# A last product turned from feature-major to token-major, with the output written token by token

**Profiler page.** One profiled execution on the slowest core, in us unless ns is written; L12 is line 12 of the kernel. 1 busy time (PEld: TensorE's weight loads), 2 busy tenths in 40 slices (PEclk: granted clock), 3 DMA queues, 4 the chain that ended last, 5 costly groups with the idle time before them and its releaser, 6 DMA issues.

```text
span 1947.5 us, 25644 instructions
## 1 busy us (share of the span) xinstructions
PE 1879.4 (97%) x8718; PEld 1524.6 (78%) x8718; DVE 831.5 (43%) x1343; ACT 474.1 (24%) x852; POOL 1314.6 (68%) x1281
## 2 busy tenths in 40 slices
PE   7999999999989999999999999899999999999997
PEld 6778888877768788888888767697876778888885
DVE  5156763268853422233057554644364172222002
ACT  3011111146641111111042244243323231111000
POOL 6666667767757777776687876372772677777764
PEclk9999999999989999999999999999999999999998
DMA  4222223232212322322233111000321212222321
GB/s 176 88 85 86 88 98 137 89 117 86 75 65 97 110 106 86 108 110 90 85 110 114 65 44 65 23 23 1 130 109 44 86 50 101 90 104 97 116 89 43
DMA packets 24545, 169.82 MB, mean 87 GB/s; under 512 B 2720, under 2 KB 2848, under 8 KB 6432
## 3 DMA queue, kind: packets, MB, share of 16 engines
q1 hardware_dynamic: 22896, 159.92, 23.0%
q10 hardware_dynamic: 1584, 9.05, 1.3%
HBM read 166.86 MB, written 2.10 MB: 87 GB/s over the span
## 4 chain that ended last, share of the span: by engine, by line
PE 91%; DVE 5%; ACT 2%; issue 1%; POOL 1%; DMA 0%; POOLq 0%; ACTq 0%; DVEq 0%
PE bank L383 22%; PE bank L384 21%; PE bank L385 21%; PE bank L421 2%; PE bank L423 2%; PE bank L422 2%; PE bank L1374 1%; PE bank L1376 1%; PE bank L1375 1%; PE bank L2003 1%; PE bank L1612 1%; PE bank L762 1%; PE bank L1586 1%; PE bank L1989 1%; PE bank L631 1%
## 5 line engine op out<-in xcount | busy, mean ns | idle before, releaser
L301 POOL TENSOR_TENSOR weights_lo<-raw_weights,weights_hi 128x512 fp32r<-128x512 f32 (+3 forms) x592 | 813.0, 1373 | 55.9 <-ACT weights_hi L318 7.5
L299 POOL TENSOR_SCALAR weights_hi<-raw_weights 128x512 fp32r<-128x512 f32 (+4 forms) x568 | 384.7, 677 | 461.9 <-PE bank L385 324.3
L383 PE MATMUL bank<-x_hi,weights_hi 128*128 128x512 f32 x1264 | 501.5, 397 | 0.2
L384 PE MATMUL bank<-x_hi,weights_lo 128*128 128x512 f32 x1264 | 492.4, 390 | 0.0
L385 PE MATMUL bank<-x_lo,weights_hi 128*128 128x512 f32 x1264 | 492.4, 390 | 0.0
L383 PEld LDWEIGHTS bank<-x_hi,weights_hi 128*128 128x128 f32 x1264 | 237.7, 188 | 53.5 <-issue 4.8
L384 PEld LDWEIGHTS bank<-x_hi,weights_lo 128*128 128x128 f32 x1264 | 237.7, 188 | 52.4 <-issue 4.1
L385 PEld LDWEIGHTS bank<-x_lo,weights_hi 128*128 128x128 f32 x1264 | 237.5, 188 | 49.8
L383 PE MATMUL bank<-ffn_y_hi,weights_hi 128*128 128x512 f32 x352 | 137.5, 391 | 1.6 <-DVE temps L1000 1.6
L385 PE MATMUL bank<-ffn_y_lo,weights_hi 128*128 128x512 f32 x352 | 137.0, 389 | 0.0
L384 PE MATMUL bank<-ffn_y_hi,weights_lo 128*128 128x512 f32 x352 | 137.0, 389 | 0.0
(11 more groups left out here) (417 smaller groups left out, 3052.8 us busy)
## 6 DMA issues: line engine op xcount, KB each, us to landing
raw_weights<-in_ffn_up SPq DMA_DIRECT2D x44, 1024.0 KB, 4.7
raw_weights<-in_ffn_down SPq DMA_DIRECT2D x16, 1408.0 KB, 5.8
raw_weights<-in_a_ug SPq DMA_DIRECT2D x16, 1024.0 KB, 4.7
raw_weights<-in_b_in SPq DMA_DIRECT2D x12, 1024.0 KB, 4.8
raw_weights<-in_a_out SPq DMA_DIRECT2D x8, 1024.0 KB, 4.7
raw_weights<-in_a_v SPq DMA_DIRECT2D x7, 1024.0 KB, 4.7
raw_weights<-in_b_out SPq DMA_DIRECT2D x8, 768.0 KB, 4.2
raw_weights<-in_gdn_qkv SPq DMA_DIRECT2D x6, 1024.0 KB, 4.8
```

The lines of the kernel that those rows point to most:

```text
L299: nc.gpsimd.tensor_scalar(hi, raw, 1.0, 0.0, ALU.mult, ALU.add).then_inc(S("units_hi"), 1)
L301: nc.gpsimd.tensor_tensor(lo, raw, hi.bitcast(F32), ALU.subtract).then_inc(units_ready, 1)
L383: nc.tensor.matmul(ps, wh, xh[:, k, :], start=k == 0, stop=False)
L384: nc.tensor.matmul(ps, wl, xh[:, k, :], start=False, stop=False)
```

**Starting point.**

| what | measured |
|---|---|
| PE, PEld busy, share of the span | 97%, 78% |
| POOL, DVE, ACT busy | 68%, 43%, 24% |
| 1850 to 1900 us: TensorE instructions, granted clock | 222 in 50.00 us, 1.00 |
| 1925 to 1948 us: PE busy, granted clock | 7.96 us, 0.63 |
| last phase, VectorE's steps for the inverse root | 12, from 1931.07 to 1933.44 us |
| last store's issue to landing, median of eight | 2.0 us, 256 KB each |

**Task.**

```python
def rms_norm_2(x, gain):
    xf = x.astype(jnp.float32)
    y = xf * lax.rsqrt(jnp.mean(xf * xf, axis=-1, keepdims=True) + EPS)
    return (y * gain.astype(jnp.float32)).astype(x.dtype)

def swiglu(x, w_gate, w_up, w_down):
    return (jax.nn.silu(x @ w_gate) * (x @ w_up)) @ w_down

# the end of the second block, and of the program
f = swiglu(rms_norm_2(h, ffn2_pre_norm[l]), ffn2_w_gate[l], ffn2_w_up[l], ffn2_w_down[l])
h = h + FFN_RESIDUAL_WEIGHT * rms_norm_2(f, ffn2_post_norm[l])   # the weight is 0.5
return h
```

**Modification.** The weights of the last product are laid out for it anew: in two halves of 512 output features, 44 units of 128 x 512 in 11 rounds. The hidden activations are now the stationary operand, a tile of 128 tokens at a time, and the weights the moving one. A bank holds 128 tokens by 512 features; half 0 is in banks 0 to 3, and half 1 in banks 4 to 7. Up to the last round a unit is used for all four token tiles. The last round waits for its four units together and then goes token tile by token tile. The squares are summed along the row by ScalarE's accumulator, so a token's sum and inverse root are one column for each tile, and the products with ones, the diagonal and the spread fall away. VectorE multiplies each bank with the gain (for which a broadcast transfer is new) and turns the residual into token-major form by 128 transposes of 32 x 32 blocks in rows of four. ScalarE, VectorE and GpSimd share the rest, and eight stores of the same size write a token-major output.

```diff
...
-    Phase("ffn2_up", 22, 16), Phase("ffn2_down", 8, 22),
+    Phase("ffn2_up", 22, 16), Phase("ffn2_down", 11, 16),
...
+    if ph.rounds % 2:
+        body(ph.rounds - 1, 0, ph.rounds // 2)
...
+        PFD = PH["ffn2_down"]
+        HALVES, WIDE = 2, 512
+        OT = place("out_tokens", 32, [TOK, HALVES, WIDE])
+        XT = place("residual_turned", 16, [KD, TOK, P])
+        GAINS = T[:, 4:6, :]
+        HALF0_SUMS, HALF1_SUMS, BASES, FINAL = SC[:, 64:68], SC[:, 68:72], SC[:, 72:76], SM[:, 0:4]
+        SCALED_BY_ACT = ((1, 0), (1, 1), (2, 1))
+        def final_bank(i, h):
+            return PS[4 * h + i]
+        def gained(i, h):
+            return OT[:, i, h, :] if (i, h) in SCALED_BY_ACT or (i, h) == (3, 1) else final_bank(i, h)
+        def residual_turned(i, h):
+            return XT[:, 4 * h:4 * h + 4, i, :]
+        def by_tile(ap):
+            return ap.rearrange("p (k f) -> p k f", f=P)
+        def half_done(i, h):
+            return PFD.used(5, 1) if h == 0 else PFD.used(PFD.rounds - 1, i)
+        def pe_final_down(pe):
+            def products(u, i):
+                h, k = divmod(u, KF)
+                j = u % 4
+                tok = tile_of(i)
+                wh = WH[:, SLOT[j]:SLOT[j] + 4, :].rearrange("p t n -> p (t n)")
+                wl = WL[:, SLOT[j]:SLOT[j] + 4, :].rearrange("p t n -> p (t n)")
+                bank = final_bank(i, h)
+                nc.tensor.matmul(bank, Y_H[:, k, tok], wh, start=k == 0, stop=False)
+                nc.tensor.matmul(bank, Y_H[:, k, tok], wl, start=False, stop=False)
+                return nc.tensor.matmul(bank, Y_L[:, k, tok], wh, start=False, stop=k == KF - 1)
+            last_round = 4 * (PFD.rounds - 1)
+            pe.wait_ge(*due("ffn2_tu", PH["ffn2_up"].rounds))
+            for u in range(last_round):
+                if u < KF:
+                    pe.wait_ge(*due("ffn2_yl", u + 1))
+                pe.wait_ge(units_ready, PFD.used(u // 4, u % 4))
+                for i in range(TOK):
+                    last = products(u, i)
+                last.then_inc(units_used, 1)
+            pe.wait_ge(units_ready, PFD.used(PFD.rounds - 1, 3))
+            for i in range(TOK):
+                for u in range(last_round, HALVES * KF):
+                    last = products(u, i)
+                last.then_inc(units_used, 1)
+        def act_final_gains(act):
+            act.dma_start(GAINS.rearrange("p a n -> p (a n)"), dram["last_gain"].partition_broadcast(P)).then_inc(S("gains_in"), 16)
+        def act_final_down(act):
+            def square(i, h):
+                act.wait_ge(units_used, half_done(i, h))
+                sums = HALF1_SUMS if h else HALF0_SUMS
+                if h:
+                    act.wait_ge(*due("f2_sq", i + 1))
+                nc.scalar.activation(T[:, i, :], final_bank(i, h), ACT.Square, accum_out=sums[:, i:i + 1]).then_inc(S("f2_sq"), 1)
+            def scale(i, h, nth_gained, nth_columns):
+                act.wait_ge(*due("f2_added", nth_gained))
+                act.wait_ge(*due("f2_diag", nth_columns))
+                nc.scalar.activation(OT[:, i, h, :], OT[:, i, h, :], ACT.Copy, scale=FINAL[:, i:i + 1]).then_inc(S("f2_rb"), 1)
+            for i in range(TOK):
+                square(i, 0)
+            for i in range(3):
+                square(i, 1)
+            scale(1, 0, 2, 2)
+            scale(1, 1, 6, 2)
+            square(3, 1)
+            act.wait_ge(*due("f2_sq", 2 * TOK))
+            nc.scalar.activation(OT[:, 3, 1, :], final_bank(3, 1), ACT.Copy, scale=0.5).then_inc(S("f2_rb"), 1)
+            scale(2, 1, 7, 3)
+        def dve_final_down(dve, step):
+            for k in range(KD):
+                for fq in range(4):
+                    for tq in range(4):
+                        src = X[32 * fq:32 * fq + 32, k, :].rearrange("p (i t) -> p i t", t=P)[:, :, 32 * tq:32 * tq + 32]
+                        last = nc.vector.transpose(XT[32 * tq:32 * tq + 32, k, :, 32 * fq:32 * fq + 32], src)
+            last.then_inc(S("f2_diag"), 1)
+            def gain(i, h):
+                dve.wait_ge(units_used, half_done(i, h))
+                dve.wait_ge(*due("f2_sq", TOK * h + i + 1))
+                nc.vector.scalar_tensor_tensor(out=gained(i, h), in0=final_bank(i, h), scalar=0.5, in1=GAINS[:, h, :], op0=ALU.mult, op1=ALU.mult).then_inc(S("f2_added"), 1)
+            def columns(at):
+                pair = slice(at, at + 2)
+                dve.wait_ge(*due("f2_sq", TOK + at + 2))
+                x = PS[1][:, 96:98]
+                step(nc.vector.scalar_tensor_tensor(out=x, in0=HALF1_SUMS[:, pair], scalar=1.0 / D, in1=BASES[:, pair], op0=ALU.mult, op1=ALU.add))
+                inverse_root(step, FINAL[:, pair], x, (PS[1][:, 128:130], SC[:, 0:2], SC[:, 32:34]))
+                dve.sem_inc(S("f2_diag"), 1)
+            def finish(i, h, nth_gained):
+                dve.wait_ge(*(due("f2_added", nth_gained) if nth_gained else due("pool_scaled", 2 * len(POOL_TILES) + 1)))
+                nc.vector.scalar_tensor_tensor(out=by_tile(OT[:, i, h, :]), in0=by_tile(gained(i, h)), scalar=FINAL[:, i:i + 1], in1=residual_turned(i, h), op0=ALU.mult, op1=ALU.add).then_inc(S("f2_x"), 1)
+            dve.wait_ge(*due("gains_in", 16))
+            for i in range(TOK):
+                gain(i, 0)
+            dve.wait_ge(*due("f2_sq", TOK))
+            step(nc.vector.tensor_scalar(BASES, HALF0_SUMS, 1.0 / D, RMS_EPS, ALU.mult, ALU.add))
+            gain(0, 1)
+            gain(1, 1)
+            dve.wait_ge(*due("f2_added", 2))
+            columns(0)
+            gain(2, 1)
+            dve.wait_ge(*due("f2_diag", 2))
+            finish(0, 0, 1)
+            finish(0, 1, 5)
+            columns(2)
+            dve.wait_ge(*due("f2_diag", 3))
+            finish(3, 0, 4)
+            finish(3, 1, None)
+            finish(2, 0, 3)
+        def pool_final_down(pool):
+            def add_residual(i, h, nth_scaled):
+                pool.wait_ge(*due("f2_rb", nth_scaled))
+                nc.gpsimd.tensor_tensor(by_tile(OT[:, i, h, :]), by_tile(OT[:, i, h, :]), residual_turned(i, h), ALU.add).then_inc(S("pool_x"), 1)
+            pool.wait_ge(*due("f2_diag", 1))
+            add_residual(1, 0, 1)
+            add_residual(1, 1, 2)
+            pool.wait_ge(*due("f2_rb", 3))
+            pool.wait_ge(*due("gains_in", 16))
+            nc.gpsimd.tensor_tensor(OT[:, 3, 1, :], OT[:, 3, 1, :], GAINS[:, 1, :], ALU.mult).then_inc(S("pool_scaled"), 1)
+            add_residual(2, 1, 4)
+        def sp_final_stores(sp):
+            pooled = len(POOL_TILES)
+            ready = {(0, 0): due("f2_x", 1), (0, 1): due("f2_x", 2), (1, 0): due("pool_x", pooled + 1), (1, 1): due("pool_x", pooled + 2),
+                     (3, 0): due("f2_x", 3), (3, 1): due("f2_x", 4), (2, 1): due("pool_x", pooled + 3), (2, 0): due("f2_x", 5)}
+            for i, h in ready:
+                sp.wait_ge(*ready[i, h])
+                sp.dma_start(out[:, i, h * WIDE:(h + 1) * WIDE], OT[:, i, h, :]).then_inc(S("stored"), 16)
+            sp.wait_ge(*due("stored", 16 * len(ready)))
...
         @block.sync
         def _(sp):
             sp_loads(sp)
-            last = {"a_out": "a_x", "b_out": "b_x", "ffn1_down": "f1_x", "mix_out": "mx_x", "mem_o": "mo_x", "ffn2_down": "f2_x"}[end]
-            for k in range(KD):
-                sp.wait_ge(*(x_ready("f2", k, True) if full else due(last, k + 1)))
-                sp.dma_start(out[:, k, :], X[:, k, :]).then_inc(S("stored"), 16)
-            sp.wait_ge(*due("stored", 16 * KD))
+            sp_final_stores(sp)
         @block.gpsimd
         def _(pool):
             pool_setup(pool)
             pool_split(pool)
             if full:
-                pool_residuals(pool, "f2", "ffn2_post", 0.5, F)
+                pool_final_down(pool)
         @block.tensor
         def _(pe):
...
                     if k == 6:
                         pe_spread(pe, "s5", DIAG, PS[6])
                 pe_ffn_up(pe, "ffn2", "s5", ("mo_f", KD), between, late)
-                pe_ffn_down(pe, "ffn2", "f2")
-                pe_sum_with_last(pe, "f2", ACC, T[:, 1, :], PS[7])
-                pe_spread(pe, "f2", DIAG, PS[6])
+                pe_final_down(pe)
         @block.scalar
         def _(act):
...
                 act_join(act, "mo", "s5", "ffn2_pre", pooled=full)
             if reached("ffn2_down"):
                 act_rows(act, "s5", PS[6], RB[:, :])
+                act_final_gains(act)
                 act_ffn_up(act, "ffn2")
-                act_ffn_down(act, "ffn2", "f2")
-                act_rows(act, "f2", PS[6], RB[:, :])
+                act_final_down(act)
         @block.vector
         def _(dve):
...
                 dve_diag(dve, step, "s5", DIAG)
                 dve.wait_ge(*due("s5_rb", 1))
                 dve_ffn_up(dve, step, "ffn2")
-                dve_ffn_down(dve, step, "ffn2", "f2")
-                dve.wait_ge(*due("f2_rb", 1))
-                for k in range(KD):
```

(19 more changed lines are left out.)

**Estimate beforehand.** TensorE was taken to bound the kernel up to the end of the last product. A tail 9.9 us shorter minus a 2.3 us stall gave 7.6 us less, 1944.3 to 1936.7 us, range 1932.5 to 1942.0.

**Effect.** About level: a run takes 0.24% less time than it did.

Over 16 runs of each kernel the median time is 1941.55 us (1939.09 to 1947.28) against 1947.11 us before (1943.84 to 1949.61). The medians differ by 5.56 us. The ratio is 0.9976 with a 95% interval of [0.9966, 0.9985], so the kernel became about 0.24% faster, 4.7 us, where 7.6 us were forecast.

A forecast was written before the change was run, and what follows sets the result against it.

The forecast's parts named there:

- the tail: From TensorE's end to the end of the span: 18.4 us before, 8.5 us forecast, 9.9 us less.
- TensorE's phase would not get shorter: Last product's phase: the number of products stays, so its some 119 us is not shortened.
- the transposes would hide: Last product's phase: the transposes and the squares of half 0 hide under its some 119 us.
- two terms of the sum: End of the kernel: 9.9 us less tail, against about 2.3 us of TensorE idling, net 7.6 us less.
- A gain of over 0.3%: Whole kernel: faster by over 0.3%, chance 0.71; 0.24 within, 0.05 slower.
- what it costs TensorE that the last round waits until its fourth unit of weights is split: Last round: TensorE idles for one split, 2.1 us plus handing over, about 2.3 us.
- the extreme case: Last round: idle gap lowers the granted clock, 48 matmuls at half speed, 10.8 us more, 1947.5 us; no separate chance.
- The 0.63: Last stretch of the kernel before: its granted clock, cited as the sign that an idle gap could lower the clock.
- TensorE's end to the last tile squared: Start of the new tail: 0.9 us until tile 3 is squared, as in the kernel before.
- inverse root of the last two tiles: New tail, after tile 3 is squared: 2.5 us for its inverse root, which took 2.4 us before.
- last passes: New tail, after the inverse root: VectorE's three last passes of 0.76 us with gaps, 2.3 us.
- last store: End of the new tail: the store costs 2.8 us, as behind the last pooled addition before.

**Why the prediction was only partly right.**

The main cause of the gain is the tail, as forecast: from TensorE's end to the end of the span 18.45 us became 9.79 us. Two parts of it shrank, by the times in the traces. The products with ones, the diagonal, the spread and the row copy took 4.6 us of the tail before (1929.98 to 1931.07 and 1933.44 to 1936.97) and are gone, because a token's sum of squares is now a sum along the row. The passes that scale, add the residual and precede the last store took 7.73 us (1936.97 to 1944.70) and now take 2.75. The new last round finishes one tile of 128 tokens after the other. With it put back to unit by unit order, where all four tiles end together, the tail was still only 12.63 us, so 5.8 of the 8.7 us come without the tile by tile finish, and 2.8 us with it. No run put the products with ones back by themselves, so how the 5.8 us divide is read from the times and not shown. That TensorE's phase would not get shorter and that the transposes would hide was right too: without the pause the phase takes 120.00 us, before 119.99.

The gain missed by 2.9 us, 7.6 forecast against 4.66 measured, in two terms of the sum that were both put too low. A gain of over 0.3%, given a chance of 0.71, did not show: it is 0.24%, with an interval of 0.15 to 0.34%. The time itself, 1941.55 us, is 4.85 us above the forecast of 1936.7, and 2.8 us of that is the base: the forecast subtracted from 1944.31 us, the median of three runs of the kernel before, where 16 runs give 1947.11.

First, what it costs TensorE that the last round waits until its fourth unit of weights is split. It was put at 2.3 us, and the pause itself measured 2.27 us. The step that failed is the full clock behind the pause: the fall of the granted clock was left out of the sum and named only as the extreme case, with all 48 products of the last round at half speed and no gain left. It did fall, but for 9 products: they took 3.72 us where nine at full speed take 9 x 0.227 = 2.04 us. That is 1.7 us more, and the whole term is 4.0 us instead of 2.3. With a spare slot that removes the pause and leaves the order as it is, the clock stayed at full, the stage took 4.0 us less and the ratio to the kernel before went from 0.9976 to 0.9953. The Trainium skill, "TensorE: Matmul & The Clock Gate", section "What's actually happening", says that the clock is gated by how busy the engine has been, with 1.2 and 2.4 GHz as its two levels; the trace agrees, with products 0.43 and 0.23 us apart.

A fall of this size could have been read in the trace of the kernel before, some 1400 us earlier (us, then busy us and instructions of PE, PEld, DVE, ACT and POOL, then the granted clock, the DMA share, GB/s):

```profile
540.00:547.90 7.90, 7.90 (x34) 5.86 (x32) 6.19 (x6) 1.94 (x3) 5.32 (x6) 1.00 0.32 101
548.00:550.50 2.50, 0.14 (x1) 0.00 (x0) 2.40 (x3) 1.94 (x3) 1.86 (x2) 1.00 0.00 0
552.00:555.40 3.40, 3.40 (x9) 2.62 (x8) 1.76 (x3) 3.38 (x5) 0.00 (x0) 0.51 0.00 0
555.50:560.00 4.50, 3.77 (x17) 2.77 (x15) 2.98 (x4) 1.25 (x2) 0.00 (x0) 1.00 0.00 0
```

TensorE stands for 2.57 us (547.98 to 550.55). From 1.5 us after it works again eight products stand 0.43 us apart, 3.4 us in all and 1.6 us more than at 0.227. The 0.63 that the kernel before shows from 1925 us on belongs to another case, a stretch in which TensorE works 7.96 of 23.00 us.

Second, the tail was forecast at 8.5 us and took 9.79:

| part | forecast | measured | why |
|---|---|---|---|
| TensorE's end to the last tile squared | 0.9 | 0.76 | as read |
| inverse root of the last two tiles | 2.5 | 3.23 | its first step took 1.09 us instead of 0.16 |
| last passes | 2.3 | 2.75 | GpSimd ends last, not VectorE |
| last store | 2.8 | 3.05 | it is issued behind another store |

The first step of the inverse root has two inputs in SBUF, and GpSimd's addition was running from 1933.86 to 1935.13; the step began at 1934.07 and ended at 1935.16. With one of the inputs moved to PSUM, the same step beside the same addition took 0.17 us and the tail 8.90 us. The Trainium skill, "SBUF — State Buffer", section "Who interferes with whom", states this: a VectorE instruction with two SBUF inputs and a GpSimd instruction that reads SBUF exclude each other, and the one issued first holds the other up. The trace agrees, with 1.09 against 0.17 us. Such a pair was there to be read before, the other way round: at 1809.17 a GpSimd split of 640 columns took 2.08 us where the mean is 1.60, since a VectorE product of two SBUF tiles had begun at 1809.12.

```profile
1809.12 0.69 DVE L1003 TENSOR_TENSOR temps<-temps 128x512 f32<-128x512 f32 x1
1809.17 2.08 POOL L301 TENSOR_TENSOR weights_lo<-raw_weights,weights_hi 128x640 fp32r<-128x640 f32 x1
```

The third part of the table points to the same exclusion, now against GpSimd: its last addition took 1.81 us instead of 1.27, starting 0.05 us after a VectorE pass with two SBUF inputs. At 1.27 us it would have ended at 1939.51, ahead of VectorE's last pass (1939.60), as the forecast had it. In all four traces with the new tail this addition starts 0.05 us behind such a pass and takes 1.81 or 1.82 us. That was read from the times and not tried by itself. The last store in program order has waited for VectorE's pass, done at 1939.60, but it stands behind the store that waits for GpSimd's addition (1940.05): that one is issued at 1940.09 and the last at 1940.5, 0.45 us after the addition's end. Before, it was 0.2 us. Whether the other order of these two stores is quicker was not tried.

**What to carry to other kernels.**

When a reordering makes the tensor engine wait once for a preparation that used to run ahead, count the wait and also the stretch at the lower clock that can follow it: here a pause of 2.27 us cost 4.0 us, more than the 2.8 us of tail that the reordering won (3.7 us where GpSimd does not hold up the small step named below). A spare buffer slot, so that the preparation stays ahead, keeps both the order and the time. In a short tail, look at which small VectorE steps read two SBUF tensors while GpSimd works: one such step of 2 columns cost 0.9 us of the end.

**What the runs showed that was not expected.**

Behind a pause of 2.27 us between two stretches of full work the granted clock was 0.55 for 3.7 us. In the run with an input of the root's first step moved to PSUM the stretch behind the same pause was granted 0.65, with 11 products instead of 9: there the slow products began four products later, and the phase was as long. A pause of 0.95 us, counted the same way, at the start of the same phase did not slow it: it took 119.99 us in the kernel before, and its 528 products at 0.227 us are 119.9 us.

The same pause is not always followed by a fall. Near 105 us, in code that all the kernels share, TensorE stands for 2.93 us; from 107 to 112 us the granted clock was then 0.66 in the traces of the kernels before and after, and 1.00 in those of the three edited kernels. So what a pause costs differs between executions. The pause before the last round was traced twice, with a fall both times, and the other executions of it were not traced.

This also bears on the start of the last phase, which moved by up to 5.4 us between executions of kernels that are the same up to there. It came at 1809.3, 1806.9 and 1803.9 us in the traces of the kernel after, of the one with the spare slot and of the one with the unit by unit order; the granted clock was 0.89, 1.00 and 1.00 from 100 to 115 us, 0.85, 0.95 and 0.95 from 540 to 575 us, and 0.95, 0.80 and 1.00 from 1240 to 1275 us. Over the 16 runs of the kernel after, the seven under 1940 us have a mean granted clock of 0.992 or 0.993, the six above 1944 us one of 0.989 or 0.990. The times go with the clock; why it falls in one execution and not in the next stays open.
